# Hybrid decoder layer, expert routing: token numbers by tile, and gathers from the token rows, in place of scattered rows

**Profile.** One profiled execution on the slowest core, in us unless ns is written; L12 is line 12 of the kernel. 1 busy time (PEld: TensorE's weight loads), 2 busy tenths in 40 slices (PEclk: granted clock), 3 DMA queues, 4 the chain that ended last, 5 costly groups with the idle time before them and its releaser, 6 DMA issues. The chain is left out here.

```text
span 1541.7 us, 31703 instructions
## 1 busy us (share of the span) xinstructions
PE 1300.5 (84%) x12154; PEld 811.5 (53%) x12155; DVE 924.8 (60%) x1534; ACT 470.1 (30%) x801; POOL 405.7 (26%) x455
## 2 busy tenths in 40 slices
PE   6999999958888887888988389950999999977987
PEld 3555566627676666666776145530455555533443
DVE  5466544446898698798896754441333433436775
ACT  3233333323443343333331122210222332322232
POOL 0022222203446346256451111205000000002231
PEclk9999999978988899999996689975999999987999
DMA  9899999979634434434400633338988995332431
GB/s 388 307 372 368 373 342 335 324 280 388 236 112 170 171 111 170 171 111 170 163 16 1 224 115 116 116 123 330 380 334 332 353 362 209 136 147 85 164 113 55
DMA packets 108940, 338.17 MB, mean 219 GB/s; under 512 B 9745, under 2 KB 43153, under 8 KB 106393
## 3 DMA queue, kind: packets, MB, share of 16 engines
q1 hardware_dynamic: 63000, 168.42, 29.4%
q0 software_dynamic: 31136, 114.57, 20.7%
q10 hardware_dynamic: 14688, 53.48, 9.5%
HBM read 203.53 MB, written 132.94 MB: 218 GB/s over the span
## 5 line engine op out<-in xcount | busy, mean ns | idle before, releaser
L317 PE MATMUL pj_ps<-pj_wh,pj_xh 128*128 128x448 f16 (+1 forms) x576 | 196.1, 340 | 14.3 <-DVE pj_wl L200 14.3
L317 PE MATMUL pj_ps<-pj_wh,pj_xl 128*128 128x448 f16 (+1 forms) x576 | 196.1, 340 | 0.0
L317 PE MATMUL pj_ps<-pj_wl,pj_xh 128*128 128x448 f16 (+1 forms) x576 | 196.1, 340 | 0.0
L2298 PE MATMUL ex_ps<-ex_w,ex_xh 128*128 x512 | 154.0, 383 | 2.6 <-issue 1.6
L200 DVE SCALAR_TENSOR_TENSOR pj_xT<-pj_xT 128x1024 f16<-128x1024 f32 x61 | 74.6, 1224 | 77.3 <-ACT pj_xT L195 77.3
L195 ACT ACTIVATE pj_xT<-pj_xT 128x1024 f16<-128x1024 f32 x61 | 64.3, 1054 | 133.3 <-DMA pj_xT<-in_wx 105.6
L1685 POOL TENSOR_TENSOR mx_ET<-mx_L,arena 128x256 f32<-128x256 f32 x80 | 78.9, 1006 | 97.3 <-ACT mx_L L1148 86.7
L2298 PE MATMUL ex_ps<-ex_w,ex_xl 128*128 x256 | 97.8, 382 | 0.0
L880 PE MATMUL mx_ps<-mx_M,mx_ET 64*64 64x64 f32 x1344 | 62.1, 246 | 40.6 <-POOL mx_ET L1685 14.9
L2404 DVE SCALAR_TENSOR_TENSOR ex_th<-ex_th,ex_ps 128x256 f32<-128x256 f32 x32 | 13.5, 420 | 131.2 <-ACT ex_th L2362 131.2
L2604 PE MATMUL fi_gate<-h_rows,fi_hh 128*128 128x512 f16 x288 | 88.8, 391 | 1.4 <-DVE fi_hl L200 1.4
(11 more groups left out here) (447 smaller groups left out, 2909.6 us busy)
## 6 DMA issues: line engine op xcount, KB each, us to landing
ex_w<-ws SPq DMA_DIRECT2D x16, 2048.0 KB, 9.6
pj_xT<-in_wx POOLq DMA_DIRECT2D x61, 512.0 KB, 6.2
ws<-pj_xT POOLq DMA_DIRECT2D x61, 512.0 KB, 6.8
mx_s0T<-in_wx ACTq DMA_DIRECT2D x35, 512.0 KB, 5.2
ws<-mx_r ACTq DMA_DIRECT2D x35, 512.0 KB, 3.9
sorted_h<-mx_zero SPq DMA_DIRECT2D x32, 512.0 KB, 8.6
arena<-ws SPq DMA_DIRECT2D x16, 1024.0 KB, 13.6
ex_x<-sorted_h POOLq DMA_DIRECT2D x32, 512.0 KB, 7.0
```

What stands on the lines that cost most here:

```text
L317: mm = nc.tensor.matmul(bank[b][:, 0:width], x[:, m, k], packed(y, u, mixed)[:, k], start=(k == 0 and n == 0), stop=(k == KD - 1 and n == 2))
L2298: m = mm(B[u][:], a[u][:, k], w, start=(k == 0 and n == 0), stop=(k == KD - 1 and n == 2))
```

**Old kernel.**

| what | value |
|---|---|
| median of the runs | 1542.94 us |
| the profiled execution's own time | 1543.43 us |
| span of its profile | 1541.7 us |
| TensorE busy | 1300.5 us (84%) |
| VectorE busy | 924.8 us (60%) |
| ScalarE busy | 470.1 us (30%) |
| GpSimd busy | 405.7 us (26%) |
| 1030 to 1080 us: TensorE, VectorE, GpSimd busy | 3.24, 14.71, 20.97 us |
| 1030 to 1080 us: DMA share, rate | 0.88, 334 GB/s |
| tile loads in the expert stage, issued at | 1080.69, 1090.75, 1098.89, 1107.75 us |

**Reference program.**

```python
def hier_moe(x, router_coarse_w, router_coarse_b, router_fine_w, router_fine_b, expert_w1, expert_w3, expert_w2):
    ...
    grp = jnp.argmax(cl, axis=-1)
    gprob = jax.nn.softmax(cl, axis=-1)[rows, grp]
    fl = (xf @ router_fine_w + router_fine_b).astype(jnp.float32).reshape(n, N_GROUPS, EXPERTS_PER_GROUP)
    top_v, top_i = lax.top_k(fl[rows, grp], TOP_K_INNER)
    top_w = jax.nn.softmax(top_v, axis=-1) * gprob[:, None]
    expert_idx = grp[:, None] * EXPERTS_PER_GROUP + top_i
    gate = jnp.sum(jax.nn.one_hot(expert_idx, N_EXPERTS, dtype=jnp.float32) * top_w[..., None], axis=1)
    h = jax.nn.silu(jnp.einsum('nd,edf->nef', xf, expert_w1)) * jnp.einsum('nd,edf->nef', xf, expert_w3)
    y = jnp.einsum('nef,efd->nd', h * gate[..., None].astype(h.dtype), expert_w2)
```

**Change tried.** The slot numbers are computed as before. From them VectorE splits tile number (slot / 128) and column (slot mod 128), compares them with constants, and makes two one-hot tables; TensorE multiplies them (18 products of 128 by 128 by 32 in fp16, summed in one bank), which gives, for each of the 4,096 slots, the number of its token, or 0 for an unused slot. That table is copied to `token_u`, and GpSimd gathers every expert tile from the token rows `h_dram`, four before the expert stage and the others in it. The scatters, `sorted_h` and the stores of zeros go. The expert of every tile (`tile_expert`) is still computed on VectorE, now between the two tables and the copy.

```diff
@@ mixer, sync
-            sp.wait_ge(half_set.sem, 3)
-            for j in range(SLOTS // P):
-                sp.dma_start(sorted_h.rearrange("(j p) (b c) -> j p b c", p=P, b=4)[j], zero[:].unsqueeze(1).broadcast_to([P, 4, 256])).then_inc(zeroed.sem, 16)
...
-            sp.wait_ge(zeroed.sem, 16 * (SLOTS // P))
@@ route
             @block.tensor
...
+                for k in range(2):
+                    pe.wait_ge(step.sem, (PLACE_READY, COL_READY)[k])
+                    for t in range(n):
+                        m = nc.tensor.matmul(ps[2][:, 0:SLOTS // P], in_col[:, k, t], token_of[:, k, t], start=k == 0 and t == 0, stop=k == 1 and t == n - 1)
+                m.then_inc(token_p.sem, 1)
             @block.gpsimd
             def _(pool):
-                pool.wait_ge(slots_d.sem, 1)
-                for t in range(n):
-                    rows = P if t < NT else TS
-                    for k in range(2):
-                        where = bass.IndirectOffsetOnAxis(ap=slot_u[0:rows, k, t:t + 1], axis=0)
-                        pool.indirect_dma_start(out=sorted_h, out_offset=where, in_=h_rows[0:rows, t], in_offset=None).then_inc(scattered.sem, 16)
-                pool.wait_ge(scattered.sem, scattered.at(1, 0))
+                pool.wait_ge(token_d.sem, 1)
+                for j in range(weights.ahead):
+                    weights.gather(pool, h_dram, token_u, j)
             @block.vector
...
                 then(nc.vector.tensor_copy(slot_u[:], slot_f[:]))
-                nc.vector.nop().then_inc(slots_d.sem, 1)
+                then(ts(place_u[:, 0], slot_u[:], 7, None, ALU.logical_shift_right))
+                then(ts(place_u[:, 1], slot_u[:], P - 1, None, ALU.bitwise_and))
+                then(nc.vector.tensor_copy(place[:], place_u[:]))
+                tile_no = rc[:, RC_TILE:RC_TILE + SLOTS // P].unsqueeze(1).broadcast_to([P, n, SLOTS // P])
+                col_no = rc[:, RC_COL:RC_COL + P].unsqueeze(1).broadcast_to([P, n, P])
+                token = rc[:, RC_ID:RC_ID + n].unsqueeze(2).broadcast_to([P, n, SLOTS // P])
+                for k in range(2):
+                    then(tt(in_tile[:, k], tile_no, place[:, 0, k].unsqueeze(2).broadcast_to([P, n, SLOTS // P]), ALU.is_equal))
+                    then(tt(token_of[:, k], in_tile[:, k], token, ALU.mult))
+                for k in range(2):
+                    then(tt(in_col[:, k], col_no, place[:, 1, k].unsqueeze(2).broadcast_to([P, n, P]), ALU.is_equal))
+                    assert done[0] == (PLACE_READY, COL_READY)[k]
                 tiles_at = rc[:, RC_TILE:RC_TILE + SLOTS // P].unsqueeze(2).broadcast_to([P, SLOTS // P, NE])
...
                 then(nc.vector.tensor_copy(tile_expert[:], te[:]))
+                dve.wait_ge(token_p.sem, 1)
+                then(nc.vector.tensor_copy(token_u[:], ps[2][:, 0:SLOTS // P]))
+                nc.vector.nop().then_inc(token_d.sem, 1)
@@ ExpertWeights
+    def gather(self, pool, h_dram, token_u, j):
+        u = j % self.ahead
+        where = bass.IndirectOffsetOnAxis(ap=token_u[:, j:j + 1], axis=0)
+        rows = h_dram.rearrange("n p d -> (n p) d")
+        pool.indirect_dma_start(out=self.x[u][:], out_offset=None, in_=rows, in_offset=where).then_inc(self.x_in[u].sem, 16)
@@ experts, gpsimd
-                for u in range(AHEAD):
-                    pool.dma_start(x[u][:], sh[u]).then_inc(x_in[u].sem, 16)
                 const.load(pool, w_ple, vec3)
-                with pool.Fori(0, NJ // AHEAD - 1) as i:
+                for i in range(NJ // AHEAD - 1):
                     const.load_part(pool, w_pgate, i)
-                    for u in range(AHEAD):
-                        j = AHEAD * i + u
+                    for j in range(AHEAD * i, AHEAD * (i + 1)):
                         pool.wait_ge(turn_p.sem, turn_p.at(j))
-                        pool.dma_start(x[u][:], sh[j + AHEAD]).then_inc(x_in[u].sem, 16)
+                        weights.gather(pool, h_dram, token_u, j + AHEAD)
```

More of the change, by code:

```diff
@@ L94 @@
 RC_SLOT, RC_OWN = RC_TRI + P, RC_TRI + P + NE
-RC_N = RC_OWN + SLOTS // P
+RC_COL = RC_OWN + NE
+RC_ID = RC_COL + P
+RC_N = RC_ID + TILES
 CHUNK = 1024
@@ L100 @@
 EARLY_CHUNKS = CHUNKS - TILE_CHUNKS * (NT - 1)
-C_READY, V2_READY, O_READY = 2, 16, 25
+C_READY, V2_READY, O_READY, PLACE_READY, COL_READY = 2, 16, 25, 56, 57
 def shape_constants():
@@ L166, in shape_constants @@
     rc[:, RC_TRI:RC_TRI + P] = s < t
+    rc[:, RC_COL:RC_COL + P] = np.arange(P)
+    rc[:, RC_ID:RC_ID + TILES] = (np.arange(TILES) * P + np.arange(P)[:, None]) * rc[:, RC_VALID:RC_VALID + TILES]
     return fc, mc, rc
@@ L482, in wait, with mixer @@
         eng.wait_ge(self.loaded, 6 * 16)
-def mixer(nc, const, arena, proj, fconst, s0T_d, r0_d, yT_d, wkv_p, ret_p, wkv_s, ret_s, w_out, wo_in, wx, ws, sorted_h):
+def mixer(nc, const, arena, proj, fconst, s0T_d, r0_d, yT_d, wkv_p, ret_p, wkv_s, ret_s, w_out, wo_in, wx, ws):
     signals = []
@@ L565, in mixer @@
         pair = [r0[:].rearrange("p b q d -> p (b q d)")[:, CHUNK * n:CHUNK * n + CHUNK].bitcast(F16).rearrange("p (h c) -> p h c", h=2) for n in range(2)]
-        zero = sb("zero", [P, 256])
         wTs = sb("wTs", [64, 2, 4, 2, TS])
@@ L654, in mixer @@
         pair_d = sig("pair_d", TILE_CHUNKS)
-        zeroed = sig("zeroed", 1, 16)
         s0T_in = sig("s0T_in", 1, 16)
@@ L1734, in start @@
                 nc.gpsimd.memset(one[:], 1.0).then_inc(half_set.sem, 1)
-                nc.gpsimd.memset(zero[:], 0.0).then_inc(half_set.sem, 1)
-                pool.wait_ge(half_set.sem, 3)
+                pool.wait_ge(half_set.sem, 2)
                 const.wait(pool)
@@ L1998, in _, with route @@
                 loop(dve, tile)
-def route(nc, soft, weights, logits, h_rows, rc, rc_in, slot_u, weight, tile_expert, done_at, sorted_h):
+def route(nc, soft, weights, logits, rc, rc_in, slot_u, token_u, weight, tile_expert, done_at, h_dram):
     n = TILES
@@ L2028, in route @@
         te = sb("te", [P, SLOTS // P])
-        ps = [ctx.enter_context(nc.psum_tensor(f"rt_ps{b}", [P, 512], F32)) for b in range(2)]
+        ps = [ctx.enter_context(nc.psum_tensor(f"rt_ps{b}", [P, 512], F32)) for b in range(3)]
+        place_u, place = sb("place_u", [P, 2, 2, n], U32), sb("place", [P, 2, 2, n])
+        in_tile = sb("in_tile", [P, 2, n, SLOTS // P])
+        token_of, in_col = sb("token_of", [P, 2, n, SLOTS // P], F16), sb("in_col", [P, 2, n, P], F16)
         step = Signal(nc, ctx, "rt_step", 1)
@@ L2032, in route @@
         count_p = Signal(nc, ctx, "rt_count_p", 1)
-        slots_d = Signal(nc, ctx, "rt_slots_d", 1)
-        scattered = Signal(nc, soft, "rt_scattered", 2 * n, 16)
+        token_p = Signal(nc, ctx, "rt_token_p", 1)
+        token_d = Signal(nc, ctx, "rt_token_d", 1)
         prio = rc[:, RC_PRIO:RC_PRIO + 4]
@@ L2160, with __init__ @@
     early = 2
-    def __init__(self, nc, ctx, arena, ws):
+    def __init__(self, nc, soft, ctx, arena, ws):
         self.ws = ws.rearrange("(e c) p h w -> e p c h w", c=PER_EXPERT)
@@ L2168, in __init__ @@
         self.ready = Signal(nc, ctx, "ex_w_ready", 1)
+        self.x = [ctx.enter_context(nc.sbuf_tensor(f"ex_x{u}", [P, D], F32)) for u in range(self.ahead)]
+        self.x_in = [Signal(nc, soft, f"ex_x_in{u}", 1, 16) for u in range(self.ahead)]
+    def gather(self, pool, h_dram, token_u, j):
[3 more added lines that the diff above has]
+        pool.indirect_dma_start(out=self.x[u][:], out_offset=None, in_=rows, in_offset=where).then_inc(self.x_in[u].sem, 16)
     def load(self, eng, e):
@@ L2179, in announce, with experts @@
         eng.sem_inc(self.ready.sem, 1)
-def experts(nc, soft, weights, ident, tile_expert, done_at, sorted_h, sorted_y, const, w_ple, w_pgate, vec3):
+def experts(nc, weights, ident, tile_expert, done_at, h_dram, token_u, sorted_y, const, w_ple, w_pgate, vec3):
     NJ = SLOTS // P
@@ L2187, in experts @@
     assert NJ % AHEAD == 0 and NJ // AHEAD == KD
-    sh, sy = (x.rearrange("(j p) d -> j p d", p=P) for x in (sorted_h, sorted_y))
+    sy = sorted_y.rearrange("(j p) d -> j p d", p=P)
+    x, x_in = weights.x, weights.x_in
     with ExitStack() as ctx:
@@ L2194, in sig @@
             return Signal(nc, ctx, "ex_" + name, per, by, primed)
-        x = ring(AHEAD, "x", [P, D])
         def halves_of(name, shape):
@@ L2203, in experts @@
         B = [ctx.enter_context(nc.psum_tensor(f"ex_ps{b}", [P, 512], F32)) for b in range(7)]
-        x_in = [Signal(nc, soft, f"ex_x_in{u}", 1, 16) for u in range(AHEAD)]
         y_out = [sig(f"y_out{u}", 1, 16, primed=True) for u in range(2)]
@@ L2760, in program @@
     ws = nc.dram_tensor("ws", (CHUNKS, P, 2, CHUNK), F16, kind="Internal").ap()
-    sorted_h = nc.dram_tensor("sorted_h", (SLOTS, D), F32, kind="Internal").ap()
     sorted_y = nc.dram_tensor("sorted_y", (SLOTS, D), F32, kind="Internal").ap()
@@ L2770, in program @@
                     lambda sp: const.load(sp, a["vecs"], a["w_lora"], a["w_gate"], a["mconst"], a["ident"]))
```

(9 more changed lines are left out.)

**After the run.** New time over old: 0.9894, so faster.

The changed kernel took 1525.8 us in the median (four runs, 1525.21 to 1532.32), the kernel before on the same chip 1542.55 us: ratio 0.9894 (95% interval 0.9867 to 0.9921), 16.7 us saved. The execution with the profile took 1532.32 us (span 1530.6), the longest of the four, so its account adds up to 11.1 us against the profiled execution of before (1543.43, span 1541.7).

What follows compares the result with a forecast made beforehand. TensorE was taken to bound the kernel, idle only before the first expert tile; 18.5 us saved there and 0.5 us for the zero stores gave 1524 us, 8 in 10 between 1516 and 1532.

Steps and rivals of the forecast that it cites:

- the stretch in which TensorE waits for the first expert tile: Between slots and expert stage: 33.6 us on the only path; what is saved there should reach the end in full.
- The new work on VectorE: Ahead of the last copy: compares and casts of 1.7, 3.0 and 0.7 us, 5.4 together; expert table 2.6, copy and hand-over 0.5.
- the first tile's way in: From the first gather's issue to the first expert transpose: 6.5 us, between a plain load's 3.7 and the last scatter's 7.4.
- the stores of zeros: At the mixer's start, behind its first two tiles' loads: removing 32 stores of 512 KB saves 0.5 us, at most some 3.
- the expert stage: Behind the first tile: TensorE busy all the time (80.00 of 80 us); gathers replace loads of the same bytes, off the path.
- The strongest way to the slower side: Last expert tiles: empty slots' gathers repeat one row; at 11 us each, 13 tiles lose 3 us each, about 1563 us.
- the gap: Between slots and first expert transpose: TensorE starts near 1059.5 instead of 1078, 18.5 us saved.

**Why the prediction was right.**

**The main cause.** The kernel became 16.7 us faster (1542.55 to 1525.8 us) because the stretch in which TensorE waits for the first expert tile became 15 us shorter: from the cast of the slots to the first expert transpose 34.1 us before, 19.2 and 18.9 us in two profiles of the changed kernel. The prediction named this stretch and said that what is taken from it reaches the end in full; of the 15 us, the expert stage behind it gave 7 back. That the stretch is worth its time is shown apart from the rest of the change: with nine of the old kernel's eighteen scatters left out, the stretch fell by 13.1 us, the expert stage behind it kept its length (296.2 us against 296.6), and the kernel took 1530.15 us against 1545.4 on the same chip.

**The new work on VectorE was sized rightly.** Forecast were 5.4 us of compares and casts, scaled from a compare of 512 elements in 0.69 us, then 2.6 us for the expert table and 0.5 us for the hand-over. Measured in the profile of the changed kernel: from the end of the slots' cast (1041.40) to the start of the expert table (1046.82) 5.4 us, from there to the start of the last copy (1049.32) 2.5 us, to the first gather (1049.86) 0.5 us. Within the 5.4 us two errors cancel: the four operations on 288 elements took 2.0 us and not 1.7, the two on 1,152 took 2.8 and not 3.0. The products ran beside it: the last nine took 0.42 us and had ended 2 us before the copy.

**The term that was mis-sized: the first tile's way in.** The prediction took 6.5 us from the first gather's issue to the first transpose; it was 10.5. What held TensorE there was not the first tile. TensorE, SyncE and GpSimd went on together at 1060.4 to 1060.9, when the bytes of all four gathers had ended (the DMA rate was 250 GB/s in the window from 1058 to 1059 us and 12 in the next). With the four gathers issued at the beginning of the next block, the first transpose started 4.34 us after the first gather's issue, released by that tile, and the stretch from the slots shrank by another 3.8 us to 15.4. So a block that ends with gathers in flight, ahead of work that needs only the first of them, cost about 4 us here. The Trainium skill, in "DMA: Bandwidth & Descriptors", section "Anatomy of one DMA — SWDGE (gpsimd) path", gives about 2.0 us and the bytes at 436 GB/s for a transfer from GpSimd; an estimate from these figures of the Trainium skill is 3.2 us for 512 KB. In the run with the gathers in the next block it was 3.27 us from the end of the issuing instruction to the transpose and 4.34 us from its start, so the trace agrees with the Trainium skill if its time is counted from that end.

**A second term that was mis-sized: the stores of zeros.** They were given 0.5 us, at most 3. In the profiles with all 32 stores the mixer's first tile took 129.3 to 132.2 us (three profiles), without them 126.0 to 127.3 (seven): 3.9 us by the medians. The prediction argued that the stores come behind the first two tiles' loads; that holds, but they shared the DMA engines with the chunks of expert weights that ScalarE splits during that tile, for which it waited 6.1 to 6.7 us with the stores and 2.7 to 4.3 without them. That ScalarE waited longer is seen; that this wait makes up the 3.9 us was not tried. In the median time the stores' return cost 3.8 us (1530.66 against 1526.85), within the spread of the runs.

**What was held to be unchanged and was not: the expert stage.** The prediction took TensorE to be busy without a gap behind the first tile and let the stage move forward as it was. In its profiles the changed kernel's stage took 304 us instead of 296.6, with one wait of 5.7 and 5.9 us for the ninth expert's weights and some 3 us of products at 0.63 us instead of 0.38 behind it. The reason is a chain that had almost no slack: SyncE loads one expert, waits until it has landed, and only then issues the next. In the kernel before, the ninth expert was announced 1.1 us before its first product; in the changed kernel 7 us later, counted from the first transpose. The delay grew over three loads: counted from the first transpose, the seventh, eighth and ninth expert's loads were issued 70.2, 84.2 and 101.1 us in, against 68.3, 81.1 and 94.0 before. The DMA engines were not full there: from 82 to 84 us their share was 0.05, at 20 GB/s, while SyncE waited for the end of the seventh expert's load. One of 16 engines working alone would give a share of 0.06, as an estimate; why the end of that load came so late is not shown. With the next load issued before the last had landed, the ninth expert's load was issued 85.4 us in, the wait was gone and the stage was 297.1 us. So the loads' order is what let a delay become a wait. What delays the chain stays open. It is not the earlier start alone: with nine scatters left out of the old kernel the stage began 13 us sooner after the slots, with the gathers in the next block 19 us, and neither had a wait. With plain loads in place of the gathers the wait was absent too (1520.9 against 1526.85 us, with overlapping intervals), but gathers ran without a wait in three profiles with the loads' order unchanged: with the stores of zeros put back, with different rows in each tile, and with the first four gathers in the next block. Whether the repeated row 0 of the empty slots has a part is not settled: with different rows the profile had no wait, but the other executions were as slow as the changed kernel's (1527.57 to 1533.67 us).

**The strongest way to the slower side didn't occur.** It had the repeated row 0 make 13 late tiles (a count that no row shows) some 3 us late each, about 1563 us. Behind the first tile no profile shows TensorE waiting for a tile's rows in the expert stage; the one long wait there is for weights. Nor did the repeated row make a gather slow: the late tiles' gathers landed 4.0 to 13.2 us after their issue (median 7.2), and with 128 different rows in each tile 4.0 to 12.9 us (median 8.4).

**The sum.** That the time came out 1.8 us from the forecast is in part luck. Forecast were 18.5 us for the gap and 0.5 for the stores, 19 together. By the profiles the gap gave 15 us and the stores about 4, and the expert stage took back 7 that were not foreseen: 12 us. The median saved 16.7 us, and 18.6 on another chip. In the profiles the rest lies in stretches that the change doesn't touch: in one of the changed kernel near its median (1526.78 us) they were 4.0 us shorter than before; in the one of its longest execution (1532.32 us) they were 2.2 us longer. The rest of the mixer alone varied between 419.9 and 429.2 us over all profiles.

**What to carry to other kernels.**

A permutation that is done by scattering whole rows to DRAM and reading them back costs issue after issue and two landings in a row before the first consumer starts; if the inverse index is cheap to make (here 8 us of small compares and 18 small products), a gather per tile leaves one landing, and only for the first tile. Issue the first gathers so that the consumer waits for its own tile and not for the end of a block that holds all of them. When a stretch ahead of a loop goes away, look at the chains inside the loop that had little slack, and give a serial chain of loads a second one in flight before it shows.

**What the runs showed of the hardware.**

Stores whose bytes were needed only much later, or never, cost time: 16.8 MB of zeros in the mixer filled the DMA engines (share 1.01 at 362 GB/s from 323 to 388 us, 0.38 without them) and made the tile beside them about 4 us longer. A gather of 128 rows of 4 KB occupied GpSimd for 0.93 to 1.07 us and the next one began some 1.25 us after it, with the repeated row and with 128 different ones; a plain load of the same bytes took 0.53 us. After 5.7 us without work TensorE's products took 0.63 us instead of 0.38 for some 3 us (granted clock 0.50 over these 3 us, 1.00 from 1166 to 1172 us and again from 1184 to 1190 us). With one load of weights in flight at a time the DMA engines' share fell to 0.05 (20 GB/s) for 2 us before the next load was issued; with two in flight it was 1.02 (420 GB/s) in the same 2 us.
